# Drawing projection steps behind transposed probabilities, and index products behind scores, in TensorE's order of work

## What was changed

Before the list of pieces is sorted, the place of each `project` piece is set right behind (0.001 units) the last `turn_p` place at or before it, and that of each `index` piece right behind the last `scores` place at or before it, in both cases only where the distance is at most 3 units. Only TensorE has pieces of these names, so no other engine's order changes.

```diff
@@ -52,6 +52,7 @@
 STEPS = 24
+REACH = 3.0
 SKEYS = PAST + DT
@@ -494,6 +495,7 @@
     sample_steps(add)
     out_steps(add)
+    steps = beside(beside(steps, "project", "turn_p"), "index", "scores")
     steps.sort(key=lambda s: s[0])
@@ -501,6 +503,17 @@
     return order, nth
+
+
+def beside(steps, name, host):
+
+    places = sorted(p for p, engine, n, which in steps if n == host and engine == "pe")
+
+    def place(p):
+        q = max((x for x in places if x <= p), default=p)
+        return q + 0.001 if p - q <= REACH else p
+
+    return [(place(p) if n == name else p, engine, n, which) for p, engine, n, which in steps]
```

## The computation

```
def index_scores(iq, ik, iw):
    s = jnp.einsum('bthd,bsd->bths', iq.astype(F32), ik.astype(F32)) * IDX_DIM ** -0.5
    return jnp.einsum('bths,bth->bts', jax.nn.relu(s), iw.astype(F32))

def sparse_attend(q, kg, vg, ok):
    ...
    s = jnp.einsum('btgrd,btkgd->btgrk', qg, kg.astype(F32)) * A_HEAD_DIM ** -0.5
    s = jnp.where(ok[:, :, None, None, :], s, NEG_INF)
    p = jax.nn.softmax(s, axis=-1)
    o = jnp.einsum('btgrk,btkgd->btgrd', p, vg.astype(F32))
...
        sc = jnp.where(vis, index_scores(iqb, ik, iwb), -jnp.inf)
        _, sel = lax.top_k(sc, topk)
...
    qa, ka, va, iq, ik, iw, za, qb, kb, vb, zb = _split(h @ w_in, AB_SIZES)
```

## Baseline

| what | value |
|---|---|
| median of 3 runs | 3308.53 us (3307.62 to 3310.19) |
| the profiled execution's own time | 3308.76 us |
| span of the profile | 3307.2 us |
| TensorE busy over the span (PE) | 3083.3 us (93%) |
| VectorE / ScalarE / GpSimd busy over the span | 55% / 44% / 25% |
| stretch 900 to 1000 us: TensorE / VectorE / ScalarE busy | 99.30 / 85.27 / 82.23 us |
| stretch 1300 to 1400 us: TensorE / VectorE / ScalarE busy | 85.66 / 86.50 / 68.14 us |
| projection matmuls (L812, PB from hT_ahead) between 400 and 1460 us | 800, 393.3 us, mean 617 ns |
| scores of 512 columns (L800, PS) between 400 and 1460 us | 328, 99.5 us, mean 658 ns |
| index products of 512 columns (L711) between 400 and 1460 us | 224, 62.2 us, mean 629 ns |

### Its profile

The page is one execution under the profiler, slowest core; times in us unless marked ns, Lnnn a source line. Parts: engine busy times, 40 slices in busy tenths (PEclk is TensorE's granted clock), DMA queues, the critical chain, the costliest instruction groups (busy, mean ns, idle before and its releaser), DMA issues. The chain is left out here.

```text
span 3307.2 us, 46808 instructions
## 1 busy us (share of the span) xinstructions
PE 3083.3 (93%) x15429; PEld 1694.7 (51%) x15429; DVE 1821.9 (55%) x3850; ACT 1443.8 (44%) x2966; POOL 837.5 (25%) x1596
## 2 busy tenths in 40 slices
PE   8998989999999999889769999999999979999998
PEld 4554434445454545445535445444444447667665
DVE  0000397788988898865221531521522757767774
ACT  2220214677786867685421121121121336655662
POOL 2333234332322221000000000000000356764671
PEclk9999999999999999899879999999999979998999
DMA  6667776655544433310565121121111233234222
GB/s 189 180 185 224 235 248 197 209 181 183 155 154 129 135 116 110 107 42 17 152 239 201 29 70 54 30 73 51 32 64 35 64 130 109 90 126 132 101 78 70
DMA packets 260395, 407.34 MB, mean 123 GB/s; under 512 B 47896, under 2 KB 131137, under 8 KB 258977
## 3 DMA queue, kind: packets, MB, share of 16 engines
q1 hardware_dynamic: 237156, 387.51, 36.5%
q0 software_dynamic: 4096, 8.40, 1.0%
q10 hardware_dynamic: 18912, 8.53, 0.9%
HBM read 324.25 MB, written 103.03 MB: 129 GB/s over the span
## 5 line engine op out<-in xcount | busy, mean ns | idle before, releaser
L2582 PE MATMUL QB<-hT,w_c 128*128 128x512 f32 x1024 | 449.3, 593 | 0.0
L812 PE MATMUL PB<-wb,hT_ahead 128*128 128x512 f32 x832 | 410.7, 620 | 7.6 <-PEq L4188 5.1
L2582 PEld LDWEIGHTS QB<-hT,w_c 128*128 128x128 f32 x1024 | 190.1, 190 | 217.6 <-issue 217.6
L358 PE MATMUL P0A<-w_all,hT 128*128 128x512 f32 (+1 forms) x816 | 269.1, 490 | 2.3 <-issue 2.3
L2433 PE MATMUL QA<-arena,hT 128*128 128x512 f32 (+1 forms) x768 | 255.2, 488 | 6.0 <-issue 3.0
L3636 PE MATMUL RPJ<-w_co,oT 128*128 128x512 f32 x544 | 244.7, 599 | 1.8 <-DVE y L3939 1.0
L961 ACT ACTIVATE signs_out<-isc,mid 128x512 bf16<-128x512 f32 (+6 forms) x168 | 229.1, 1364 | 20.4 <-DVE mid L1105 19.7
L1117 DVE TENSOR_SCALAR_CACHE_REDUCE band<-isc,mid 128x384 bf16<-128x384 f32 (+6 forms) x168 | 236.4, 1407 | 1.3
L812 PEld LDWEIGHTS PB<-wb,hT_ahead 128*128 128x128 f32 x832 | 147.0, 195 | 160.6 <-issue 145.4
L1005 ACT COPY ptT<-PT 128x512 f32<-128x512 f32 (+3 forms) x320 | 162.0, 518 | 124.9 <-PE PT L823 124.2
L3212 POOL TENSOR_SCALAR stat<-stat 128x1 f32<-128x1 f32 x16 | 3.1, 191 | 818.5 <-POOLq L122 818.5
(11 more groups left out here) (545 smaller groups left out, 5416.6 us busy)
## 6 DMA issues: line engine op xcount, KB each, us to landing
wb<-in_w_in_ab SPq DMA_DIRECT2D x272, 512.0 KB, 4.2
out_c_all<-crow SPq DMA_DIRECT2D x256, 64.0 KB, 1.8
pra<-out_pr_all SPq DMA_DIRECT2D x16, 546.0 KB, 4.9
x_rows<-in_x_all SPq DMA_DIRECT2D x17, 512.0 KB, 5.6
out_hT_all<-hT SPq DMA_DIRECT2D x17, 512.0 KB, 3.1
arena<-out_c_all SPq DMA_DIRECT2D x17, 512.0 KB, 4.5
arena<-out_gc_rows SPq DMA_DIRECT2D x17, 512.0 KB, 4.2
cv<-out_c_all SPq DMA_DIRECT2D x17, 512.0 KB, 5.2
```

The source lines that it names most:

```text
L358: ins = pe.matmul(PA[u % 6][:, 0:b - a], hT[:, t % 3, c, :], w_all[:, c, a:b], start=(c == 0), stop=(c == KD - 1))
L812: ins = pe.matmul(b_bank(g, n)[:, :], h_of(g)[:, 2 * q + k, :], wb[:, u % 4, k, :], start=(q == 0 and k == 0), stop=(q == 3 and k == 1))
L2582: ins = pe.matmul(PB[b % 2][:, 0:N], w_c[:, c, b * P:(b + 1) * P], hT[:, c, 0:N], start=(c == 0), stop=(c == KD - 1))
```

## Expected

TensorE's instruction order was taken to bound the kernel from about 600 to 1400 us; some 30 saved changes of matmul kind at about 0.095 us gave 2.9 us, about 2.5 us kept: 3306.0 us, range 3300.5 to 3312 us.

## On the chip

Change in run time: +0.23%.

The kernel became slower: 3315.28 us as the median of 20 runs (3311.29 to 3326.45) against 3309.71 us for the kernel before in the same sessions (20 runs, 3300.38 to 3314.45). The ratio is 1.0023, with a 95% interval of 1.0017 to 1.0030, that is 5.6 to 9.9 us. The spans of the two profiles differ by 6.2 us.

A forecast was written before the change was run, and what follows sets the result against it.

The forecast's parts named there:

- bound by TensorE's fixed order of instructions: Between about 600 and 1400 us: TensorE's instruction order sets the time, read from 99.30 us busy of 100 (900 to 1000 us).
- the eight long waits of scores for VectorE: Scores on TensorE wait 27.3 us for VectorE's masked scores, up to 7.6 us each; steps ending so pass on no gain.
- The way it could end slower: An earlier step stands before a wait; 13 steps each losing 0.66 us would end near 3317 us; slower by over 0.2%: 0.12.
- Scores pushed behind a projection so that VectorE's masks and then the exponents start late: One of two examples of an earlier step standing before a wait; given no price of its own.
- weight loads that wait for the projection's copy: Weight loads waiting until the previous bank is copied out: 18 times, 11.8 us; another average wait, 0.66 us, in 13 steps.
- as many seams as before: Most projection steps already stand directly behind transposes, or pass over something that leaves the count of kind changes unchanged.
- some 30 seams: Kind changes saved: about 4 in tile 12, 12 in tiles 8 to 11, 14 in 4 to 7; about 2.9 us.
- the hand count: Following the diff's places for each kind of step gave some 30 matmul kind changes saved, about 2.9 us.

## Looking back

### Why the prediction was wrong

- **The outcome and its cause.** The forecast was 2.5 us faster; the kernel became 7.6 us slower (ratio 1.0023). The cause is five projection steps that the change drew ahead of a scores piece on TensorE, at the end of tiles 8 to 11 and once in tile 12. VectorE waits for exactly these scores, and it sets the pace there: over the steps of tiles 8 to 12 the five swaps lengthened its waits for scores from 25.0 to 30.9 us and the steps from 417.8 to 424.0 us. With only these five pieces put back, every other move kept, the kernel took 3305.98 us (ratio to before 0.9993, 0.9984 to 1.0003); with these five alone it took 3317.30 us (1.0025, 1.0015 to 1.0035). In that run VectorE's new waits before the five pieces add up to 7.15 us. Part of the loss in the medians goes with a lower granted clock of TensorE (last section); whether the longer waits bring that on is not shown.
- **The step that failed: "bound by TensorE's fixed order of instructions".** The prediction read it off the stretch from 900 to 1000 us, where TensorE is busy for 99.30 us of 100, and carried it over to 1400 us. From 1011 us on TensorE itself stands still at the second chunk of scores of each of the tiles 9 to 12 (6.00, 1.69, 7.55 and 3.76 us before the change), until VectorE has ranked and masked and comes to the first chunk. From 1018 to 1182 us VectorE is busy for 146.4 of 163.8 us, less than TensorE with 154.4, but a piece at a tile's end that reaches VectorE late delays all that it does next. Between the same two points the change left VectorE's work at 146.5 us and made the stretch 167.3 us long.
- **The wait was seen, but only half of what follows from it.** The prediction knew the eight long waits of scores for VectorE (27.3 us) and concluded that part of the gain would be lost. That part was sound. It should also have concluded that in these steps a swap on TensorE can do harm where VectorE waits for a piece that gets later: with the five swaps alone, each projection step of 1.72 us in front of scores became 1.1 to 1.7 us of new waiting in VectorE.
- **The way it could end slower was named, but priced on the wrong wait.** "Scores pushed behind a projection so that VectorE's masks and then the exponents start late" stood there, with about 3317 us; the price came from weight loads that wait for the projection's copy, a wait that fell from 11.8 to 8.2 us. That 3317 us lies near the measured 3315.28 us is luck. The places of the diff would have given the right price: in the steps of tiles 8 to 11, with three chunks of keys, a projection at place 75 moves to 73.67 past scores at 74.33, and in tile 12 one at 36.5 moves to 35 past scores at 36. Five such swaps times up to 1.7 us is 8.5 us. They leave the number of seams as it was, so in the forecast's count they could only be among the moves that leave "as many seams as before".
- **The gain: right in kind, wrong in size, and hardly to be seen in the time.** The forecast counted some 30 seams, places where one kind of matmul follows another, that the change would save. A change of matmul kind does cost about 0.095 us (a projection step takes 1.72 us with none beside it, 1.81 with one, as from 1077.37 to 1079.18 us after the change, and 1.91 with two). The Trainium skill, "TensorEngine Tiling (Array Packing)", section "Key Properties", says that changing the tiling mode drains TensorE; the rows agree and give the size. But the hand count was too high: the two lists differ by 17 (one more in tile 4, one fewer in tiles 5 to 7 each, three fewer in tiles 8 to 12 each), 1.6 us instead of 2.9. The miss is in tiles 4 to 7, where 14 were counted and only two go. Fifteen of the 17 lie in tiles 8 to 12, mostly where VectorE sets the pace. In tiles 5 and 6 the steps did get 0.17 and 0.27 us shorter, and tile 7's got 0.48 us longer. The kernel that keeps all the saved seams without the five swaps is not measurably faster than before (0.9984 to 1.0003, which does not exclude a gain of 1.6 us either).
- **That such a swap costs nothing where VectorE comes to the scores late anyway** was tried by itself: four projections drawn ahead of scores in tiles 4 to 7 left the time at 3310.32 us (1.0002, 0.9993 to 1.0011). They stood ahead of the first chunk of a head pair; a tile's last scores were not tried there.

### What to carry to other kernels

Before reordering the list of a busy engine, read the waits at the points where stages hand over: if the busiest engine stands still there for another one, that other engine may set the pace, and the first question about each swap is whether a piece that it waits for gets later. List every pair whose order really changes; here five harmful swaps among some fifty moves outweighed all the saved seams. A rule by distance ("at most 3 units earlier") should stop at pieces that feed the pacing engine.

### What the runs showed of the hardware

After a wait TensorE's clock can be lower, and then the loss grows. Stretches of 4 us from tile 10's second chunk of scores on (columns: stretch, length, busy time and count of PE, PEld, DVE, ACT and POOL, then the granted clock, DMA share and GB/s). Before, after a wait of 1.69 us, the clock stays at full speed:

```profile
1097.40:1101.40 4.00, 4.00 (x14) 1.84 (x15) 3.93 (x8) 1.78 (x6) 0.00 (x0) 1.00 0.02 5
1101.40:1105.40 4.00, 4.00 (x18) 1.76 (x18) 3.93 (x13) 2.96 (x4) 1.27 (x1) 1.00 0.68 199
```

With the five swaps alone, after a wait of 2.81 us:

```profile
1100.00:1104.00 4.00, 4.00 (x10) 1.92 (x10) 3.93 (x8) 0.00 (x0) 0.00 (x0) 0.50 0.01 2
1104.00:1108.00 4.00, 4.00 (x7) 1.58 (x6) 3.03 (x8) 0.71 (x3) 0.00 (x0) 0.50 0.33 107
```

A granted clock of 0.50 is the 1.2 GHz level: 17 matmul records in these 8 us instead of 32. VectorE then waited 2.84 us for the next scores, and this step became 84.06 us long instead of 78.96. The whole change, after a wait of 2.85 us, had 0.74 and 0.84 in the same two stretches; with the five pieces put back the wait was only 1.73 us and the clock still 0.76 and 0.81. So the length of the wait alone doesn't decide it, and some of the difference between single profiles may be chance. The Trainium skill, "TensorE: Matmul & The Clock Gate", Part 1, says that idleness throttles this clock to half and activity releases it; the rows agree in so far as the clock was 0.50 behind the wait of 2.81 us and 1.00 again 12 us later.

The runs suggest what this is worth. The mean granted clock of a run lay between 0.965 and 0.969 in the 25 runs of the kernel before and between 0.963 and 0.967 in the 20 of the whole change, and in both the runs with the lower clock tend to be the longer ones. At the same 0.967, fifteen runs of the kernel before have a mean of 3308.4 us and five of the whole change 3312.3 us. By that estimate about 4 us of the loss stand at an equal clock, and the rest goes with a lower one. It is rough, because the runs are of different sessions and the clock is given to three places.
